# A gated MLP block: GELU as one ScalarE function, the norm's affine part on VectorE, mixing two slices at a time

### What does this kernel compute?

```python
def gmlp_mixer(n, w_in, ln_g, ln_b, w_s, b_s, w_out):
    b, s, _ = n.shape
    z = jax.nn.gelu(n @ w_in)                  # 256x1024 @ 1024x4096
    u, v = jnp.split(z, 2, axis=-1)
    v = layer_norm(v, ln_g, ln_b)
    v = v.reshape(b, s // CHUNK, CHUNK, GMLP_GROUPS, GMLP_GROUP_DIM)   # chunks of 128, 16 groups of 128
    causal = jnp.tril(jnp.ones((CHUNK, CHUNK), dtype=w_s.dtype))
    w = w_s * causal
    sv = jnp.einsum('gtc,bncgd->bntgd', w, v) + jnp.transpose(b_s)[None, None, :, :, None]
    return (u * sv.reshape(b, s, GMLP_HALF)) @ w_out                   # 256x2048 @ 2048x1024
```

### Which lines change?

GELU becomes one ScalarE instruction per 512 columns, read from PSUM (`Gelu_apprx_tanh`, with the token's scale); it frees the PSUM pair itself. The layer norm's centring, root, gain and bias become two VectorE passes per 512 columns and tile, in the plan's steps of the U groups; GpSimd keeps the root and the loads. Two slices are mixed in one pair of banks, right behind the GELU of their U group; that of slices 0 and 1 stands before the last U group in the plan. The output projection takes units 0 to 7 for tile 0 and then for tile 1, then units 8 to 15 for both, where tile 1 was 7 units behind tile 0.

```diff
-    def __init__(self, name, source, arrival, chain, lag=None):
...
+    def __init__(self, name, source, arrival, chain, lag=None, halves=False):
         self.name, self.source, self.arrival, self.chain, self.lag = name, source, arrival, chain, lag
+        self.halves = halves
         self.emptied_by = lambda b: [c for c in chain(b) if isinstance(c, tuple) and c[0] in EMPTIES][0]
...
         order = []
-        for i in range(n + lag):
+        if g.halves:
+            lag = n // 2
+            order = [(b, i) for i0 in (0, lag) for b in range(NB) for i in range(i0, i0 + lag)]
+        for i in range(0 if g.halves else n + lag):
             if i < n:
...
             def items(b):
-                first = [plan.seen("ws_turn", 3), ("gelu0", "V", s0, b), 1, ("gelu1", "V", s0, b), 1, ("gelu2", "V", s0, b), 1]
-                if s0 == 2:
-                    first += [("ln_stats", b), 1, ("ln_norm", b)]
-                return first
+                first = [plan.seen("ws_turn", 3), ("gelu", "V", s0, b), 1]
+                return first + ([("ln_stats", b), 1, ("ln_ready", b)] if s0 == 2 else [])
             return items
...
                 free = [plan.seen("mix_turn", b, 1)] if s0 == 2 else []
-                return free + [("gelu0", "U", s0, b), 1, ("gelu1", "U", s0, b), 1, ("gelu2", "U", s0, b)]
+                return [plan.seen("ln_affine", s0 + 1, b), *free, ("gelu", "U", s0, b), ("mix", b, s0), 2, ("mix_u", b, s0), 3,
+                        ("mix_turn", b, s0), 1, ("yT", s0, b), ("mix_turn", b, s0 + 1), 1, ("yT", s0 + 1, b)]
             return items
...
                     for b in range(NB):
-                        items += [plan.seen("ln_norm", b), ("ln_affine", s, b), 1]
+                        items += [plan.seen("ln_ready", b), ("ln_affine", s, b), 1]
                     if s < 2:
...
                     if s == 1:
-                        items += [6]
+                        items += [3]
                 plan.chain(2, *items, ("post_load_after_ln",))
...
         for s0 in (0, 2):
-            if s0 == 2:
-                for b in range(NB):
-                    items = []
-                    for s in range(4):
-                        items += [plan.seen("gelu2", "U", s // 2 * 2, b), plan.seen("ln_affine", s, b), ("mix", b, s), 1,
-                                  ("mix_u", b, s), 6, ("mix_turn", b, s), 1, ("yT", s, b)]
-                    plan.chain(2, *items)
             g = Group(("gelu", "U", s0), nT, n_arrival("gmlp"), gu_items(s0))
...
             plan.group(g)
-        g = Group(("gmlp_out",), yT, out_of(tbank, "yT"), add_chain("gmlp_out", True, "f1"), 7)
+        g = Group(("gmlp_out",), yT, out_of(tbank, "yT"), add_chain("gmlp_out", True, "f1"), halves=True)
         groups["gmlp_out",] = g.add(w_gmlp_out, [(0, BANK, "D0"), (BANK, BANK, "D1")])
...
-            def mix(b, s):
-                e.wait_ge(ln_made.sem, ln_made.after((s, b)))
-                i = take_pair(("mix", b, s))[0]
-                for k in range(4):
-                    g = 4 * s + k
-                    ins = e.matmul(i[:, k * P:(k + 1) * P], wsT[:, g, :], g_v[:, b, g * P:(g + 1) * P], start=True, stop=True,
-                                   skip_group_check=True)
-                ins.then_inc(product.sem, product.mark(("mix", b, s)))
+            def mix(b, s0):
+                e.wait_ge(ln_made.sem, ln_made.after((s0 + 1, b)))
+                two = take_pair(("mix", b, s0))
+                for k in range(8):
+                    g = 4 * s0 + k
+                    ins = e.matmul(two[k // 4][:, k % 4 * P:(k % 4 + 1) * P], wsT[:, g, :], g_v[:, b, g * P:(g + 1) * P], start=True,
+                                   stop=True, skip_group_check=True)
+                ins.then_inc(product.sem, product.mark(("mix", b, s0)))
             def mix_turn(b, s):
-                e.wait_ge(pairs.sem(("mix", b, s)), pairs.emptied(("mix", b, s)))
+                if s % 2 == 0:
+                    e.wait_ge(dve_out.sem, dve_out.after(("y", s, b)))
+                else:
+                    e.wait_ge(pairs.sem(("mix", b, s - 1)), pairs.emptied(("mix", b, s - 1)))
                 transpose(("yT", s, b), [us[s % 2][:, b, k * P:(k + 1) * P] for k in range(4)])
...
-            def gelu0(kind, s0, b):
+            def gelu(kind, s0, b):
                 g = groups["gelu", kind, s0]
-                two = banks_of(("gelu", kind, s0, b))
+                event = ("gelu", kind, s0, b)
+                two = banks_of(event)
                 if kind == "V" and s0 == 0:
...
                     e.wait_ge(unit_used.sem, unit_used.after((g.last_unit(str(n)), b)))
-                    e.activation(dst, two[n], ACT.Square, scale=r_(b)).then_inc(act_out.sem, act_out.mark(("gelu0", kind, s0 + n, b)))
...
-            def gelu1(kind, s0, b):
-                for n in range(2):
-                    dst = g_v[:, b, (s0 + n) * BANK:(s0 + n + 1) * BANK] if kind == "V" else us[n][:, b, :]
-                    e.wait_ge(dve_out.sem, dve_out.after(("gelu1", kind, s0 + n, b)))
-                    e.activation(dst, dst, ACT.Tanh, scale=SQ2PI).then_inc(tanh_made.sem, tanh_made.mark(("gelu1", kind, s0 + n, b)))
...
-            def gelu2(kind, s0, b):
-                if kind == "U":
-                    for n in range(2):
-                        dst = us[n][:, b, :]
-                        e.wait_ge(dve_out.sem, dve_out.after(("gelu2", s0 + n, b))) if n == 0 else \
-                            e.wait_ge(pairs.sem(("gelu", "U", s0, b)), pairs.emptied(("gelu", "U", s0, b)))
-                        e.activation(dst, dst, ACT.Copy, scale=r_(b)).then_inc(act_out.sem, act_out.mark(("u", s0 + n, b)))
+                    ins = e.activation(dst, two[n], ACT.Gelu_apprx_tanh, scale=r_(b))
+                    if n == 0:
+                        ins.then_inc(act_out.sem, act_out.mark(event))
+                ins.then_inc(pairs.sem(event), 1)
...
                 e.wait_ge(turned_out.sem, turned_out.after(("yT", s, b)))
-                hi_of(("yT", s, b), yT, 4 * s, 4, b, tbank, 0.5)
+                hi_of(("yT", s, b), yT, 4 * s, 4, b, tbank)
...
-            def gelu1(kind, s0, b):
-                two = banks_of(("gelu", kind, s0, b))
-                for n in range(2):
-                    dst = g_v[:, b, (s0 + n) * BANK:(s0 + n + 1) * BANK] if kind == "V" else us[n][:, b, :]
-                    e.wait_ge(act_out.sem, act_out.after(("gelu0", kind, s0 + n, b)))
-                    e.tensor_scalar(dst, dst, 0.044715, 1.0, ALU.mult, ALU.add).then_inc(chain.sem, chain.mark())
-                    e.wait_ge(chain.sem, chain.n)
-                    e.scalar_tensor_tensor(out=dst, in0=dst, scalar=r_(b), in1=two[n], op0=ALU.mult,
-                                           op1=ALU.mult).then_inc(dve_out.sem, dve_out.mark(("gelu1", kind, s0 + n, b)))
...
-            def gelu2(kind, s0, b):
-                event = ("gelu", kind, s0, b)
-                two = banks_of(event)
-                for n in range(2):
-                    dst = g_v[:, b, (s0 + n) * BANK:(s0 + n + 1) * BANK] if kind == "V" else us[n][:, b, :]
-                    e.wait_ge(tanh_made.sem, tanh_made.after(("gelu1", kind, s0 + n, b)))
-                    ins = e.scalar_tensor_tensor(out=dst, in0=dst, scalar=1.0, in1=two[n], op0=ALU.add, op1=ALU.mult)
-                    if n == 0:
-                        ins.then_inc(dve_out.sem, dve_out.mark(("gelu2", s0, b) if kind == "U" else ("gelu2v", s0, b)))
-                    else:
-                        ins.then_inc(pairs.sem(event), 1)
-                    if kind == "V":
+            def gelu(kind, s0, b):
+                if kind == "V":
+                    event = ("gelu", kind, s0, b)
+                    for n in range(2):
                         if n == 0:
-                            e.wait_ge(dve_out.sem, dve_out.n)
+                            e.wait_ge(act_out.sem, act_out.after(event))
                         else:
                             e.wait_ge(pairs.sem(event), pairs.emptied(event))
-                        e.bn_stats(bn[:, b, s0 + n, :], dst).then_inc(chain.sem, chain.mark())
+                        e.bn_stats(bn[:, b, s0 + n, :], g_v[:, b, halves(s0 + n)]).then_inc(chain.sem, chain.mark())
...
                 e.wait_ge(chain.sem, chain.n)
-                e.tensor_scalar(stat[:, b, 10:11], stat[:, b, 9:10], r_square_half(b), 0.5, ALU.mult, ALU.mult).then_inc(chain.sem, chain.mark())
-                e.wait_ge(chain.sem, chain.n)
-                e.tensor_scalar(stat[:, b, 10:11], stat[:, b, 10:11], LN_EPS, None, ALU.add).then_inc(means.sem, means.mark(("ln", b)))
...
-            def ln_norm(b):
-                e.wait_ge(roots.sem, roots.after(("ln", b)))
-                e.tensor_scalar(stat[:, b, 11:12], stat[:, b, 10:11], r_half(b), None, ALU.mult).then_inc(chain.sem, chain.mark())
-                e.wait_ge(chain.sem, chain.n)
```

(60 more changed lines are left out.)

### Where does the old version spend its time?

How to read it: one execution, slowest core, us unless ns; L and a number is a source line. 1 busy time by engine, 2 the same in 40 slices (tenths; PEclk the granted TensorE clock), 3 DMA queues, 4 the chain that set the end, 5 groups by cost and what they waited for, 6 DMA issues and landing times.

```text
span 1768.7 us, 19735 instructions
## 1 busy us (share of the span) xinstructions
PE 1636.0 (92%) x7758; PEld 1348.1 (76%) x7758; DVE 1049.3 (59%) x1357; ACT 782.9 (44%) x1049; POOL 112.5 (6%) x149
## 2 busy tenths in 40 slices
PE   5999996699999799998789999999997878999998
PEld 4888784578888688886678888888876647878887
DVE  6555578556664755637547563766467644565653
ACT  5444554345453544436435443544354423444442
POOL 2000006000000100001000000000021200010000
PEclk9999998899999899999889999999998858999999
DMA  7655565336655545645306564665473401456552
GB/s 228 195 185 175 182 202 181 128 96 202 191 191 160 167 145 189 206 151 167 131 28 213 185 205 152 205 191 186 148 201 107 143 1 39 176 166 192 189 168 83
DMA packets 132941, 285.15 MB, mean 161 GB/s; under 512 B 11298, under 2 KB 25888, under 8 KB 132848
## 3 DMA queue, kind: packets, MB, share of 16 engines
q1 hardware_dynamic: 129728, 275.35, 48.7%
q0 software_dynamic: 2640, 7.59, 1.5%
q10 hardware_dynamic: 480, 0.93, 0.1%
HBM read 282.78 MB, written 1.06 MB: 160 GB/s over the span
## 4 chain that ended last, share of the span: by engine, by line
PE 77%; DVE 12%; ACT 5%; issue 3%; POOL 1%; DMA 1%; DVEq 0%; ACTq 0%; POOLq 0%
PE ps L794 23%; PE ps L796 23%; PE ps L795 23%; DVE w_lo L1329 5%; PE ps L784 3%; ACT w_hi L1067 3%; PE ps L999 1%; DVE gained L1352 1%; PE ps L963 1%; PE ps L962 1%; DMA g_v<-in_gmlp_w_s 1%; ACT work L1094 1%; POOL stat L1896 1%; ACT nT_hi L1078 0%; PE ps L864 0%
## 5 line engine op out<-in xcount | busy, mean ns | idle before, releaser
L1329 DVE TENSOR_TENSOR w_lo<-w_raw,w_hi 128x1024 fp32r<-128x1024 f32 (+2 forms) x525 | 646.7, 1239 | 439.3 <-ACT w_hi L1067 424.1
L1067 ACT ACTIVATE w_hi<-w_raw 128x1024 fp32r<-128x1024 f32 (+2 forms) x525 | 548.0, 1053 | 490.2 <-PE ps L796 479.0
L794 PE MATMUL ps<-w_hi,nT_hi 128*128 128x512 f32 (+2 forms) x1504 | 580.2, 386 | 10.8 <-DVE w_lo L1329 9.2
L796 PE MATMUL ps<-w_hi,nT_lo 128*128 128x512 f32 (+2 forms) x1504 | 568.0, 378 | 0.0
L795 PE MATMUL ps<-w_lo,nT_hi 128*128 128x512 f32 (+2 forms) x1504 | 567.5, 377 | 0.0
L794 PEld LDWEIGHTS ps<-w_hi,nT_hi 128*128 128x128 f32 x1504 | 287.7, 191 | 62.6 <-DVE w_lo L1329 11.8
L796 PEld LDWEIGHTS ps<-w_hi,nT_lo 128*128 128x128 f32 x1504 | 286.7, 191 | 52.1
L795 PEld LDWEIGHTS ps<-w_lo,nT_hi 128*128 128x128 f32 x1504 | 287.5, 191 | 47.8
L794 PE MATMUL ps<-w_hi,f_hT_hi 128*128 128x512 f32 x528 | 209.3, 396 | 0.0
L796 PE MATMUL ps<-w_hi,f_hT_lo 128*128 128x512 f32 x528 | 208.4, 395 | 0.0
L795 PE MATMUL ps<-w_lo,f_hT_hi 128*128 128x512 f32 x528 | 208.3, 394 | 0.0
(11 more groups left out here) (304 smaller groups left out, 1219.3 us busy)
## 6 DMA issues: line engine op xcount, KB each, us to landing
w_raw<-in_ffn_w_gate SPq DMA_DIRECT2D x132, 512.0 KB, 4.3
w_raw<-in_ffn_w_up SPq DMA_DIRECT2D x132, 512.0 KB, 4.6
w_raw<-in_ffn_w_down SPq DMA_DIRECT2D x132, 512.0 KB, 3.9
w_raw<-in_w_in SPq DMA_DIRECT2D x36, 512.0 KB, 3.5
w_raw<-in_gmlp_w_in SPq DMA_DIRECT2D x32, 512.0 KB, 4.1
w_raw<-in_gmlp_w_out SPq DMA_DIRECT2D x16, 512.0 KB, 4.3
w_raw<-in_mla_w_o SPq DMA_DIRECT2D x8, 512.0 KB, 4.1
w_raw<-in_w_out SPq DMA_DIRECT2D x8, 512.0 KB, 4.8
```

Of the source, the lines that this page charges most:

```text
L794: e.matmul(dst, x[0], w[0], start=start, stop=False, skip_group_check=True)
L796: return e.matmul(dst, x[1], w[0], start=False, stop=stop, skip_group_check=True)
L1067: e.activation(w_hi[:, j % SPLIT, 0:a * w], w_raw[:, j % RAW, 0:a * w], ACT.Copy).then_inc(hi_made.sem, hi_made.mark(j))
L1329: e.tensor_tensor(w_lo[:, j % SPLIT, 0:a * w], w_raw[:, j % RAW, 0:a * w], hi.bitcast(F32), ALU.subtract).then_inc(lo_made.sem, lo_made.ma ...
```

### What were the times without the change?

| what | value |
|---|---|
| time, median of 3 | 1774.41 us (1774.01 to 1775.38) |
| the profiled execution's own time, and its span | 1770.51 us, 1768.7 us |
| busy over the span: PE, DVE, ACT, POOL | 92%, 59%, 44%, 6% |
| mean `w_lo` split (L1329) over the whole span | 1239 ns |
| gated MLP stage, 215 to 420 us: busy PE, DVE, ACT, POOL | 169.26, 146.71, 94.73, 44.67 us |
| in it, DVE on GELU's formula (L1468, L1470, L1479) and on centring (L1503) | 31.2 and 2.7 us |
| in it, POOL on gain and bias (L1864, L1866) | 28.4 us |
| in it, ACT on tanh (L1139), on scaling U (L1147), on the square (L1133) | 10.1, 5.7 and 10.0 us |
| landing of `gmlp_w_s` (1 MB, one load by POOL) | 10.6 us |

### Faster or slower?

New time over old: 0.9756, so faster.

The changed kernel takes 1729.92 us (median; 1728.73 to 1731.80) against 1774.53 us for the kernel before, with one more run of it: a ratio of 0.9756, with a 95% interval of 0.9744 to 0.9767, 44.6 us less.

What follows compares the result with a forecast made beforehand. The prediction took TensorE, 92% busy, to bound the kernel, though idle in this stage. It summed 31 us idle time + 2 for low-clock matmuls - 4 for waiting transposes = 29, giving 1745 us, range 1737 to 1757 us.

Steps and rivals of the forecast that it cites:

- the last VectorE pass of the written-out GELU: GELU of U: the mixing waits 24.2 us for this pass and the next matmuls 7.2 us, 31.4 in all.
- the sum 31 + 2 - 4: Forecast gain of 29 us: 31 idle time, plus 2 for low-clock matmuls, less 4 for possibly waiting transposes.
- Idle time, 31 us forecast: TensorE between 280 and 360 us: 31.3 us idle in three windows, forecast to go with the GELU pass.
- The three windows that were summed: Three 20 us windows between 280 and 360 us, with TensorE idle for 6.8, 15.3 and 9.2 us.
- One or two us for matmuls that ran at the low clock: TensorE's matmuls in this stage: one or two us gained, as they ran partly at 1.2 GHz; 2 counted.
- I take off 4 us: Tile 1, first U group: eight splits, several affine and eight mixing passes on VectorE may delay transposes; 4 us lost.
- The low end of the range, 1737 us: Whole kernel: the case where all of the idle time goes and the clock is better.
- the stretch of the splits from 1239 to 1428 ns: Weight splits on VectorE: stretch read as GpSimd's doing, going with its 28.4 us; worth 10 us of VectorE.
- the prediction's 22 and 10 us: VectorE: some 22 us lighter after GELU, centring and affine changes, plus 10 us from weight splits no longer stretched.
- The affine part on VectorE: Affine part of the layer norm moved to VectorE: 16 passes at about 748 ns, 12 us.
- The strongest way to the other side: Affine passes ahead of splits wait for loads, up to 10.6 us twice, plus 12 us: 1776 us; no chance stated.

### Why the prediction had the mechanism and missed the size

**The main cause was the one predicted.** The prediction said that TensorE's mixing (its product over tokens in the gated MLP) waited for the last VectorE pass of the written-out GELU, and that taking this pass out of the path gives the idle time back. With GELU as one ScalarE function and nothing else of the change, the kernel took 1733.95 us, 40.2 us less than before. With the other three parts and GELU written out it took 1770.41 us, 0.13% less than before.

**What made that GELU expensive.** It was four visits in turn: ScalarE squares, VectorE forms the polynomial, ScalarE takes the tanh, VectorE multiplies, and until then the product's pair of PSUM banks is held. In the code the mixing does not read U: it waits for the norm and for a free pair of banks (`take_pair`), and the last GELU pass is what frees the pair. So in the kernel before, the held banks are how the delay reached TensorE, in all 31.4 us of waits for that pass. The VectorE visits also queued behind weight splits: before the longest of TensorE's waits ended (17.8 us, in the kernel before), seven splits stood ahead of the GELU passes (start, us, what):

```profile
294.44 15.71 DVE w_lo L1329 x7
```

In the changed kernel, writing GELU out again cost 40.5 us; adding passes of nearly the same total length (28.9 us) to VectorE off that path cost 13.5. So two thirds of the price did not come from the amount of VectorE work; which of hand-overs, held banks, plan steps and ScalarE's extra passes weighs most stays open.

**The size: 29 us were forecast and 44.6 measured.** The mechanism was right, and the steps that failed are sizes: three terms of the sum 31 + 2 - 4 were too cautious, and the sum was then subtracted from a median that the profiled execution did not match. The 15.6 us between forecast and measurement divide into these four, to within 0.3 us:

- Idle time, 31 us forecast: 34.0 us went. The three windows that were summed were the worst ones, not the whole stage (35.7 us idle before, 1.7 us after): 3.0 us.
- "One or two us for matmuls that ran at the low clock", set at 2: TensorE's busy time for the same work fell by 5.8 us while its mean granted clock rose from 0.93 to 1.00: 3.8 us. The rows had it: the three windows had 13.17, 4.73 and 10.75 us of work at mean clocks of 0.83, 0.57 and 0.83, so by estimate 0.17 x 13.17 + 0.43 x 4.73 + 0.17 x 10.75 = 6.1 us of it would fall away at full clock.
- "I take off 4 us" for VectorE's work while tile 1 of the first U group ran, which was put at twice TensorE's time: TensorE waited for none of it: 4 us. In the changed kernel, from the mixing of tile 0 to that of tile 1 (275.33 to 288.95 us), VectorE was busy for 10.7 of 13.6 us, with three weight splits and not eight. Even over 280 to 300 us, where it was busy for 19.1 of 20 us, TensorE did not wait.
- The idle time was read from one execution of 1770.51 us and subtracted from a median of 1774: 5.1 us lie between the two profiled executions and the medians. Executions of the kernel before spread from 1769.3 us at a mean clock of 0.960 to 1775.4 us at 0.955, so its low clock varies from one to the next; that this cost goes with the idle time is not shown.

The low end of the range, 1737 us, was meant to be all of the idle time and a better clock. It allowed 37 us for them; they came to 34.0 + 5.8 = 39.8 us, and the choice of executions added the rest.

**GpSimd.** The prediction read the stretch of the splits from 1239 to 1428 ns as GpSimd's doing, worth 10 us of VectorE. The stretch is real: beside GpSimd's passes eight splits took 2.17 us each, and without them a split takes 1.22. The Trainium skill, "SBUF — State Buffer", section "Who interferes with whom", states that a VectorE instruction with two SBUF inputs contends with a GpSimd instruction that reads SBUF; the trace agrees, with 2.17 against 1.22 us. The amounts were right: VectorE's busy time in the stage fell from 154.84 to 122.13 us, by 32.7, where the prediction's 22 and 10 us add up to 32. But the stretch was not what stopped TensorE: with GELU alone changed the slow splits stayed, and TensorE worked on at full clock; with GELU written out in the changed kernel a split took 1.22 us, and the time was 1770.41 us all the same. It had a share in the wait of 17.8 us before, where the seven splits took 2.24 us each; what taking GpSimd's passes away from that kernel alone would give was not run.

**The affine part on VectorE** was priced rightly: 16 passes of 743 to 753 ns, 12 us. The strongest way to the other side was that these passes, ahead of the weight splits in VectorE's list, wait twice for loads of gain and bias and give the idle time back. It did not come: the loads made VectorE wait once, 3.0 us (the row below, from the changed kernel), and TensorE did not feel it.

```profile
DVE g_v L1475 <- DMA gained<-in_gmlp_ln_b: 3.0, 1, 3.0
```

**The other parts are worth little.** Undone alone in the changed kernel, the affine part costs 5.7 us, the mixing in pairs 5.6 us, the halves of the projection 0.2 us. All three undone together, which is the kernel before with GELU alone changed, cost 4.0 us, and there the intervals of the ratio to the kernel before overlap (0.9744 to 0.9767 and 0.9752 to 0.9786). One reason that the costs do not add up is that the parts need one another: the early mixing wants its affine part early, and with gain and bias on GpSimd it waited 3.8 us for them, which the late mixing does not.

### What carries over to other kernels?

Where the row of waits names the last pass of a small chain that hops between two engines, price the chain by its turns in the ordered lists and by the buffers it holds meanwhile, not by the durations of its passes alone, and look first for one instruction on one engine that replaces it. When idle time of TensorE goes, count the work that ran at the lower clock beside it as well, over the whole stage: busy time times the missing share of the clock, window by window. An engine that is 95% busy takes nothing back unless something waits for it at that place.

### What did the runs show of the hardware?

- One wait of TensorE of 3.8 us was followed by 5 us of full work at a mean granted clock of 0.58; the kernel with gain and bias on GpSimd again, which had this wait, took 5.7 us longer. The kernel with the mixing one slice at a time again, with waits of 1.4 us at most there, kept 1.00 in all its windows from 295 to 335 us.
- The new function's table load cost ScalarE 1283 ns before the first GELU (at 235.9 us), and nothing that TensorE waited for. The Trainium skill, "ScalarE: Activation LUTs", section "What ACT_TABLE_LOAD costs", gives about 1283 ns for the load itself; the trace agrees.
- GpSimd is slowed by the splits as well: in the kernel with GELU alone changed the same multiplication over 128x512 took 1.29 to 2.21 us, by spans that are rough on this engine.
